# Two constant matrices built on VectorE instead of transferred, and the parameter columns moved from SyncE's queue to ScalarE's

## The chip, the cores and the metric

One program runs on all eight cores of one Trainium2 chip. Each core computes 64 of the 512 positions of the output and does the projection of keys and values for all positions itself, so that no core waits for another. The metric is the device time of one execution in microseconds, which is the time of the slowest core. Lower is better.

## What is computed

One decoder layer at width 1024 over 512 positions, in fp32. Cut to what matters here:

```python
mod = silu(c) @ w_ada + b_ada                      # six vectors of 1024
h = rmsnorm(x, g_mix) * (1 + sc_m) + sh_m
proj = h @ w_in                                    # queries, keys, values of both head groups
o_a = moba_attention(qa, ka, va, tab_a)            # 8 heads
o_b = nsa_attention(qb, k_cmp, v_cmp, k_s, v_s, k_w, v_w, gates, tab_b)   # 8 query heads, 2 KV groups
x = x + gt_m * (concat(o_a, o_b) @ w_out)
h = rmsnorm(x, g_ffn) * (1 + sc_f) + sh_f
x = x + gt_f * ((silu(h @ w_gate) * (h @ w_up)) @ w_down)
```

`k_cmp` is the compressed key, which goes through an RMS norm over its 64 elements; the second `rmsnorm` needs the sum of squares of each row of x over all 1024 columns.

## The kernel before, in words

The kernel is written by hand, engine by engine: each engine has its own list of instructions, and semaphores order them between engines. A transfer is an instruction in the list of the engine that issues it. SyncE (SP) issues nearly all weights, in the order in which they are used; GpSimd (POOL) issues the `ada_l` slabs for the later modulation vectors; ScalarE (ACT) issues a few small ones.

The work in order of time:

- The start. SP issues x in four transfers of 512 KB (`xs`, `s_x[0..3]`), with the parameter columns `par` (128 x 87) behind the first of them. Then come the first slab of `w_ada` (`main`), the shape constants `shp` (128 x 417), and in turn slabs `wraw` of the key and value weights and further slabs `main`. ACT issues the bias table `relS` and the one-hot matrix `onehS`, then computes `silc` = silu(c) out of `par`, loads the table of Sqrt and squares the eight pieces of x (L476), two to each transfer. VectorE (DVE) adds the squares (L717), TensorE (PE) sums them over partitions (L1031).
- Stage 1. In eight steps kk PE computes one slab of the modulation (`rows`, L1012) and its columns (`columns`, L1019), DVE and ACT form the normalised and modulated h in a high and a low part (`prepare`, L727 to L740), split the weights in the same way (L486, L747), and PE multiplies (L1057, L1078). `rows(e)` waits for the slab `main` of number e and releases its slot for the slab e + 4.
- Stages 2 and 3 finish the key and value projection; PE also does the queries, the gates and the compression MLP (`hidden`, L1221). The fourth step of `hidden` releases the slot into which SP then loads the last slab of `w_out` and, behind it, the first FFN weights.
- Attention, output projection, the FFN (L1344, L1364), the result.

`shp` holds side by side the 128 x 128 identity `ident`, the matrix `blk1` (ones where row and column lie in the same half of 64), the matrix `pairm` (ones where row and column agree modulo 64), a mask of 32 columns and a selector column. `ident` is used by all transposes. `blk1` is used once, by L1264 (the sum of squares of the compressed key). `pairm` is used once, in two matmuls at L1317 (the sum of squares of the two halves of a row of x).

Of the kernel before, what the change touches and what calls it, by code (L numbers as in the profile page):

```python
# [22 lines left out]
ALU = mybir.AluOpType  # L23
# [3 lines left out]
P = 128  # L27
# [35 lines left out]
C_BLK = C_FAR + 8  # L63
N_COLS = C_BLK + 8
G_QA, G_KA, G_QB, G_KSL, G_KWN, G_KCMP = range(6)
S_ID, S_BLK, S_PAIR, S_MASK = 0, 128, 256, 384
S_SEL = S_MASK + NC
S_W = S_SEL + 1
V_GTM, V_SCF, V_SHF, V_GTF = range(4)
# [7 lines left out]
def layer(nc, xT, cols, shc, oneh, rel, off, gain, ada_e, ada_l, wkv1, wkv2, wq, w1, wo, gu0, gu1, dn,  # L77
# [5 lines left out]
    with ExitStack() as top:  # L83
# [8 lines left out]

        par = sb("par", [P, N_COLS])
        shp = sb("shp", [P, S_W])
        ident, blk1 = shp[:, S_ID:S_ID + P], shp[:, S_BLK:S_BLK + P]
        pairm = shp[:, S_PAIR:S_PAIR + P]
        ones = sb("ones", [P, TOK])
        eps = sb("eps", [P, 1])
        silc = sb("silc", [P, KD])
# [67 lines left out]
        with ExitStack() as c:  # L167
# [39 lines left out]
        s_par, s_shc, s_rel, s_gl, s_w2, s_off, s_gff, s_bvd = map(  # L207
            sem, "par_in shc_in rel_in gl_in w2_in offs_in gff_in bias_dram".split())
# [19 lines left out]
            sem, "R_built gelu_done hidT_psum hidT_evac kc_psum kc_evac kc_ss kc_std kc_normed".split())  # L228
        s_sc, s_cm, s_cx, s_pc, s_pcT, s_pce, s_cch = map(
            sem, "c_scores c_masked c_exp c_probs c_probsT c_probsT_evac c_chain".split())  # L230
        s_S, s_L, s_E, s_rec, s_Psc, s_T, s_PTe, s_pvA, s_pvB, s_mixA, s_mixB = map(
            sem, "S_psum logits exp_done rec_done P_scaled PT_psum PT_evac moba_psum nsa_psum moba_mix nsa_mix"
            .split())
# [89 lines left out]
        @block.sync  # L323
        def _(sp):
            for i in range(4):
                sp.dma_start(xs[:, 2 * i:2 * i + 2, :], xT[i]).then_inc(s_x[i], 16)
                if i == 0:
                    sp.dma_start(par[:, :], cols).then_inc(s_par, 16)

            def keyval(w):  # L330
                if KD <= w < KD + 2:

                    sp.wait_ge(s_bvp, 1)
                elif w >= 4:
                    sp.wait_ge(s_wlo, raw_free(w))
                sp.dma_start(raw_slot(w), wkv1[w] if w < KD else wkv2[w - KD]).then_inc(raw_sem(w)[0], 16)

            def mainw(j):
                if j >= 4:
                    sp.wait_ge(s_used, j - 3)  # L340
                src = ada_e[j] if j < I_Q else wq[j - I_Q] if j < I_C else w1[j - I_C] if j < I_O else wo[j - I_O]
                sp.dma_start(main[:, main_slot(j), :], src).then_inc(s_m[main_slot(j)], 16)

            def next_offset(v):

                sp.wait_ge(s_lc, KD * (v - 1) + 1)
                offset(v)

            def offset(v):
                sp.dma_start(offs[0:1, :], off[v:v + 1, :]).then_inc(s_off, 16)  # L350

            mainw(0)
            sp.dma_start(shp[:, :], shc).then_inc(s_shc, 16)
            keyval(0)
            mainw(1)
            keyval(1)
            sp.wait_ge(s_init, 1)
            offset(0)
            for kk in range(2, KD):
                mainw(kk)  # L360
                keyval(kk)
            keyval(KD)
            keyval(KD + 1)
            for j in range(4):
                mainw(I_Q + j)
                if j == 0:
                    next_offset(1)
                else:
                    keyval(KD + 2 * j)
                    keyval(KD + 2 * j + 1)  # L370
            for j in range(4):
                mainw(I_C + j)
                if j == 2:
                    next_offset(2)
                keyval(2 * KD + j)
            for j in range(4):
                keyval(2 * KD + 4 + j)
            for j in range(4):
                mainw(I_O + j)
                if j == 2:  # L380
                    next_offset(3)

            def ffn(f):
                kind, i = order_f[f % NS]
                if f >= NS:
                    sp.wait_ge(s_fu, f - NS + 1)
                elif kind == "w":
                    sp.wait_ge(s_used, I_O + 1 + i)
                elif kind == "a":
                    sp.wait_ge(s_lc, 30 + 2 * i)  # L390
                elif kind == "z":

                    sp.wait_ge(s_pw, N_KV if i % 2 else 2 * KD + 4)
                elif i == 0:

                    sp.wait_ge(*dict(c=(s_kc, 1), m=(s_pvA, 1), n=(s_pvB, 1))[kind])
                if f < N_F - 1:
                    sp.dma_start(f_slot(f)[:, 0:f_width(f)], f_src(f)).then_inc(f_sem(f)[0], 16)
                else:
                    for i, s_ in enumerate((f_sem(f)[0], s_last)):  # L400
                        sp.dma_start(f_slot(f)[:, D * i:D * i + D], f_src(f)[:, D * i:D * i + D]).then_inc(s_, 16)

            for f in range(N_F):
                ffn(f)
            result(sp, 0)
            sp.wait_ge(s_out, 64)
# [55 lines left out]
        def _(act):  # L462
            act.dma_start(relS, rel).then_inc(s_rel, 16)
            act.dma_start(onehS[:, 0:BVW], oneh).then_inc(s_rel, 16)
            act.wait_ge(s_par, 16)
            nc.scalar.activation(silc[:, :], par[:, C_C:C_C + KD], ACT.Silu).then_inc(s_silc, 1)

# [47 lines left out]
            for b in range(2):  # L515
# [3 lines left out]
                for g in range(2):  # L519
# [3 lines left out]
                    i = nc.scalar.activation(kcE[h, b, :], e[:, 1 - g, :], ACT.Copy)  # L523
# [49 lines left out]
            for g in range(2):  # L573
                h = slice(64 - 64 * g, 128 - 64 * g)
                i = nc.scalar.activation(Kst[h, g, :, 0:SEQ // 2],
                                         KEX_BANK[h, :].rearrange("p (b m) -> p b m", b=2), ACT.Copy)
# [32 lines left out]
            for v in range(4):  # L609
                i = nc.scalar.activation(qbd[64:P, v, :, 64:P],  # L610
                                         view(MISC[64:P, 0 if v == 0 else 64:512], [[P, 4], [1, TOK]]),
                                         ACT.Copy, scale=gv[64:P, v:v + 1])
# [64 lines left out]
            for c in range(2):  # L677
                c_ = slice(256 * c, 256 * c + 256)
                act.wait_ge(s_x1, c + 1)
                i = nc.scalar.activation(h2[:, 0, c_], x1[:, c_], ACT.Square, accum_out=small[:, 16 + c:17 + c])  # L680
# [20 lines left out]
        def _(dve):  # L701
            STT = nc.vector.scalar_tensor_tensor
            TT = nc.vector.tensor_tensor
            dve.wait_ge(s_par, 16)
            nc.vector.tensor_scalar(bg[:, :], par[:, C_BSC:C_BSC + KD], 1.0, None, ALU.add).then_inc(s_pre, 1)
            g_ = lambda i: par[:, C_GAIN + i:C_GAIN + i + 1]
# [12 lines left out]
            def rows_out(e):  # L719

                dve.wait_ge(s_used, e + 1)
                nc.vector.tensor_copy(mrow, MISC[:, 256:512]).then_inc(s_mrow, 1)
# [87 lines left out]
            cp.then_inc(s_bvs, 1)  # L810
            prepare(0)
            rows_out(1)

            for kk in range(1, KD):
                prepare(kk)
# [186 lines left out]
        def _(pe):  # L1002
# [238 lines left out]
            for kk in range(KD):  # L1241
                w = 2 * KD + kk
                pe.wait_ge(s_wlo, w + 1)
                for t in range(4):
                    if kk == 0:
                        pe.wait_ge(*((s_ev1, 3), (s_qev, 1), (s_ev2, 1), (s_ev2, 2))[t])
                    mm = tokens(P3_BANK[t], w, t, 0)
                    if kk == KD - 1 and t < 3:
                        mm.then_inc(s_pp, 1)
                mm.then_inc(s_pw, 1)  # L1250
                if kk < 4:
                    hidden(kk)
                    if kk == 2:
                        reduce_late(V_SCF, ADA)
                elif kk == 4:
                    pe.wait_ge(s_gelu, 1)
                    for ht in range(2):
                        mm = nc.tensor.transpose(MISC[:, P * ht:P * ht + P], hidn[:, P * ht:P * ht + P], ident)
                    mm.then_inc(s_hT, 1)
                elif kk == 5:  # L1260
                    compressed()
                elif kk == 6:
                    pe.wait_ge(s_kce, 2)
                    MM(MISC[:, 416:416 + NC], blk1, kcw[:, 2, :], start=True, stop=True).then_inc(s_kcs, 1)  # L1264

            def project(half):
# [46 lines left out]
            project(1)  # L1313

            pe.wait_ge(s_x1s, 1)
            for c in range(2):
                mm = MM(ps[7][:, 0:1], pairm, small[:, 16 + c:17 + c], start=(c == 0), stop=(c == 1))  # L1317
            mm.then_inc(s_x1p, 1)
# [55 lines left out]
def shape_constants(core):  # L1374
    shc = np.zeros((P, S_W), np.float32)
    i = np.arange(P)
    shc[:, S_ID:S_ID + P] = np.eye(P)
    shc[:, S_BLK:S_BLK + P] = i[:, None] // 64 == i // 64
    shc[:, S_PAIR:S_PAIR + P] = i[:, None] % 64 == i % 64
    first = (TOK * (core + 1) + CS * np.arange(NC)) % SEQ  # L1380
    q = TOK * core + i % 64
    hidden = (first + CL - 1 > q[:, None]) | (first + CL > SEQ)
    shc[:, S_MASK:S_MASK + NC] = np.where(hidden, NEG, 0.0)
    shc[::32, S_SEL] = 1.0
    return shc, (~hidden.all(axis=1)).astype(np.float32)
# [92 lines left out]
```

## Time and profile before

| | us |
|---|---|
| time, median of 3 runs | 270.19 (269.82 to 271.27) |
| time of the profiled execution | 269.95 |
| its span, slowest core (core 0) | 267.6 |
| spans of the eight cores | 264.5 to 267.6 |

The profiled execution took 269.95 us and its slowest core spans 267.6 us from the first to the last instruction, so 2.35 us lie around the span. Everything below is on core 0 where no other core is named.

### The profile page before, as it was taken

What the parts mean: (1) busy time and instruction counts of PE and PEld (TensorE: products, weight loads), DVE (VectorE), ACT (ScalarE), POOL (GpSimd) and SP (SyncE); (2) the same over time, 40 slices, a digit from 0 to 9 for tenths busy, and PEclk for the clock granted to TensorE, in tenths of its full rate; (3) what the DMA queues carried; (4) which work ended last, traced back from release to release, by engine and by line L of the source; (5) the groups of instructions that cost most, each with busy time, mean ns of one, the idle gap of its engine ahead of it and who ended that gap; (6) DMA issues with size and microseconds to landing.
All of it is one profiled execution on the core that took longest, in us unless ns stands there. A gap on an engine that the chain in (4) does not pass through costs nothing.

```text
span 267.6 us, 3381 instructions; the slowest of 8 cores (264.5 to 267.6 us)
## 1 busy us (share of the span) xinstructions
PE 228.5 (85%) x1304; PEld 135.3 (51%) x1304; DVE 125.6 (47%) x224; ACT 91.0 (34%) x181; POOL 32.8 (12%) x54
## 2 busy tenths in 40 slices
PE   2358999998989999899999997698399999996664
PEld 0046777765855568666688554343233333453332
DVE  0526476675717984864565888940740101010002
ACT  5423223322654239694234754632400000000000
POOL 6004000040000761300111000200000000000000
PEclk9999999999999999999999999999689999999999
DMA  7999999999999999999869999999999999999992
GB/s 159 302 319 333 313 327 329 325 314 324 326 319 343 328 322 314 317 296 319 290 239 281 323 329 337 339 334 345 323 322 363 315 331 345 326 345 336 349 330 73
DMA packets 18035, 83.66 MB, mean 313 GB/s; under 512 B 2349, under 2 KB 3022, under 8 KB 12132
## 3 DMA queue, kind: packets, MB, share of 16 engines
q1 hardware_dynamic: 12552, 65.42, 74.7%
q0 software_dynamic: 4928, 17.63, 19.9%
q10 hardware_dynamic: 540, 0.40, 0.6%
q8 instruction: 10, 0.16, 0.2%
q14 instruction: 5, 0.04, 0.0%
HBM read 83.12 MB, written 0.33 MB: 312 GB/s over the span
## 4 chain that ended last, share of the span: by engine, by line
PE 57%; DMA 28%; DVE 6%; ACT 5%; issue 2%; SPq 2%; DVEq 0%
PE ps L1057 19%; DMA main<-ada_e_dram 16%; PE ps L1344 12%; DMA main<-dn_dram 12%; PE ps L1068 3%; PE ps L1221 3%; PE ps L1274 3%; PE ps L1078 3%; PE ps L1012 2%; PE ps L1132 1%; PE ps L1159 1%; PE ps L1170 1%; DVE acc_l L765 1%; PE ps L1141 1%; PE ps L1364 1%
## 5 line engine op out<-in xcount | busy, mean ns | idle before, releaser
L1057 PE MATMUL ps<-whi,hhi 128*128 128x512 f32 x96 | 40.0, 417 | 1.2 <-ACT VB L604 1.2
L1057 PE MATMUL ps<-whi,hlo 128*128 128x512 f32 x96 | 37.6, 392 | 0.0
L1057 PE MATMUL ps<-wlo,hhi 128*128 128x512 f32 x96 | 37.5, 391 | 0.0
L765 DVE SCALAR_TENSOR_TENSOR acc_l<-ring_a,silc,acc_l 128x1024 f32<-128x1024 f32 x24 | 32.7, 1364 | 1.6 <-DMA ring_a<-ada_l_dram 1.1
L486 ACT ACTIVATE whi<-wraw 128x512 fp32r<-128x512 f32 (+1 forms) x20 | 14.2, 713 | 31.3 <-DMA wraw<-wkv_dram 18.4
L1057 PEld LDWEIGHTS ps<-whi,hhi 128*128 128x128 f32 x96 | 18.0, 188 | 11.9 <-issue 6.9
L431 POOL DMA_DIRECT2D ring_a<-ada_l_dram x28 | 15.1, 550 | 69.1 <-DVE acc_l L765 40.6
L747 DVE TENSOR_TENSOR wlo<-wraw,whi 128x512 fp32r<-128x512 f32 (+1 forms) x20 | 17.1, 852 | 13.3 <-ACT whi L486 13.3
L1057 PEld LDWEIGHTS ps<-whi,hlo 128*128 128x128 f32 x96 | 18.0, 188 | 4.1
L1057 PEld LDWEIGHTS ps<-wlo,hhi 128*128 128x128 f32 x96 | 18.1, 188 | 3.1
L990 DVE TENSOR_TENSOR actn<-ps,sil 128x512 f32<-128x512 f32 (+1 forms) x3 | 1.9, 645 | 37.3 <-ACT sil L693 37.3
L1344 PE MATMUL ps<-ringz,xof 128*64 128x512 f32 (+1 forms) x64 | 14.6, 597 | 0.7 <-ACT xof L686 0.7
L997 DVE TENSOR_TENSOR h<-ps,mod 128x256 f32<-128x256 f32 x2 | 0.8, 420 | 26.5 <-PE ps L1364 26.5
L1012 PE MATMUL ps<-main,silc 128*32 128x256 f32 x128 | 10.3, 447 | 2.9 <-DMA main<-ada_e_dram 2.8
L647 ACT ACTIVATE PT<-ps 128x512 f32<-128x512 f32 x12 | 7.1, 597 | 15.0 <-PE ps L1141 15.0
L693 ACT ACTIVATE sil<-ps 128x512 f32<-128x512 f32 (+1 forms) x3 | 1.7, 561 | 29.4 <-PE ps L1344 29.4
L1364 PE MATMUL ps<-main,actT 128*64 128x256 f32 x64 | 7.8, 386 | 4.5 <-DMA main<-dn_dram 4.5
L1141 PEld LDWEIGHTS ps<-shp,L 128*128 128x128 f32 x48 | 5.3, 141 | 11.6 <-DVE L L927 7.3
L1141 PE MATMUL ps<-shp,L 128*128 128x128 f32 x48 | 7.4, 281 | 4.4 <-DVE L L927 3.4
L1344 PEld LDWEIGHTS ps<-ringz,xof 128*64 128x64 f32 x64 | 4.8, 150 | 9.0 <-issue 7.9
L497 ACT ACTIVATE hhi<-buf,sh 128x512 fp32r<-128x512 f32 x8 | 5.8, 725 | 10.2 <-DVE buf L737 10.2
L1068 PE MATMUL ps<-main,ho 128*64 128x512 f32 x32 | 7.7, 604 | 1.3 <-ACT VA L513 1.3
(195 smaller groups left out, 375.6 us busy)
## 6 DMA issues: line engine op xcount, KB each, us to landing
ring_a<-ada_l_dram POOLq DMA_DIRECT2D x28, 512.0 KB, 12.4
main<-ada_e_dram SPq DMA_DIRECT2D x8, 1024.0 KB, 23.2
main<-wq_dram SPq DMA_DIRECT2D x4, 1024.0 KB, 28.8
main<-w_dram SPq DMA_DIRECT2D x4, 1024.0 KB, 12.8
main<-wo_dram SPq DMA_DIRECT2D x4, 1024.0 KB, 9.1
ringz<-gu_dram SPq DMA_DIRECT2D x4, 1024.0 KB, 20.7
main<-gu_dram SPq DMA_DIRECT2D x4, 1024.0 KB, 20.8
main<-dn_dram SPq DMA_DIRECT2D x4, 1024.0 KB, 32.7
```

What stands on the lines that cost most here:

```text
L431: pool.dma_start(late_slot(h), ada_l[h]).then_inc(late_sem(h)[0], 16)
L486: nc.scalar.activation(split(0, w), raw_slot(w), ACT.Copy).then_inc(s_whi, 1)
L747: TT(split(1, w), raw_slot(w), split(0, w).bitcast(F32), ALU.subtract).then_inc(s_wlo, 1)
L765: ins = STT(acc_l[:, :], w_, s_, acc_l[:, :], ALU.mult, ALU.add)
L1012: mm = MM(MISC[q:q + 32, 256:512], view(silc[:, k:k + 1], [[0, 32]]), main[:, main_slot(e), 256 * k:256 * k + 256], start=(k < 4), stop=(k ...
L1057: mm = MM(bank[:, :], H[h][:, kk, P * t:P * t + P], split(p, w)[:, c0:c0 + 512], start=(kk == 0 and i == 0), stop=(kk == KD - 1 and i == 2))
L1068: mm = MM(Q_BANK[64 * a:64 * a + 64, :], ho[:, kk, :], main[:, main_slot(I_Q + j), c:c + HALF], start=(kk == 0), stop=(kk == KD - 1))
L1078: mm = MM(ps[b][:, :], split(w, kk)[:, P * b:P * b + P], H[h][:, kk, :], start=(kk == 0 and i == 0), stop=(kk == KD - 1 and i == 2))
L1141: mm = nc.tensor.transpose(T_BANK[t % 2][:, P * j:P * j + P], L[:, t % 4, P * j:P * j + P], ident)
L1221: mm = MM(MISC[64 * kv:64 * kv + 64, 0:256], R[:, kv, c, :, :].rearrange("p g n -> p (g n)"), main[:, main_slot(I_C + j), 512 * c4 + 256 * ...
L1344: mm = MM(ps[1 + 2 * (s % 2) + b][64 * a:64 * a + 64, 0:w], h2T[:, kk, :], f_slot(f)[:, c:c + w], start=(kk == 0), stop=(kk == KD - 1))
L1364: mm = MM(Y_BANK[b][64 * a:64 * a + 64, 0:256], actT[:, i, :], f_slot(f)[:, c:c + 256], start=(i == 0), stop=(i == N_HID - 1))
```

## The change

Three things:

1. `blk1` and `pairm` leave the transferred constants. `shp` shrinks from 417 to 161 columns. `blk1` is written by four memsets of 64 x 64 at the head of DVE's list. `pairm` is made of two additions of 128 x 64 out of `ident`, between DVE's second copy of modulation rows and the second `prepare`. A new semaphore `s_ones` counts the two, and PE waits for it ahead of the two uses.
2. The transfer of `par` moves from SP's list, where it stood behind the first part of x, to ACT's list behind `onehS`.
3. So x is issued in one run of four transfers.

```diff
-        ident, blk1 = shp[:, S_ID:S_ID + P], shp[:, S_BLK:S_BLK + P]
-        pairm = shp[:, S_PAIR:S_PAIR + P]
+        ident = shp[:, S_ID:S_ID + P]
+        blk1 = sb("blk1", [P, P])[:, :]
+        pairm = sb("pairm", [P, P])[:, :]
...
             for i in range(4):
                 sp.dma_start(xs[:, 2 * i:2 * i + 2, :], xT[i]).then_inc(s_x[i], 16)
-                if i == 0:
-                    sp.dma_start(par[:, :], cols).then_inc(s_par, 16)
...
             act.dma_start(onehS[:, 0:BVW], oneh).then_inc(s_rel, 16)
+            act.dma_start(par[:, :], cols).then_inc(s_par, 16)
             act.wait_ge(s_par, 16)
...
+            for a in range(2):
+                for b in range(2):
+                    i = nc.vector.memset(blk1[64 * a:64 * a + 64, 64 * b:64 * b + 64], float(a == b))
+            i.then_inc(s_ones, 1)
             dve.wait_ge(s_par, 16)
...
             rows_out(1)
+
+            dve.wait_ge(s_shc, 16)
+            for a in range(2):
+                i = TT(pairm[:, 64 * a:64 * a + 64], ident[:, 0:64], ident[:, 64:128], ALU.add)
+            i.then_inc(s_ones, 1)
...
                     pe.wait_ge(s_kce, 2)
+                    pe.wait_ge(s_ones, 1)
                     MM(MISC[:, 416:416 + NC], blk1, kcw[:, 2, :], start=True, stop=True).then_inc(s_kcs, 1)
...
             pe.wait_ge(s_x1s, 1)
+            pe.wait_ge(s_ones, 2)
```

What this does to the lists of instructions. SP's list at its start, before (-) and now (+); `cols_dram` is the source of `par` and `shc_dram` that of the constants:

```order
-L326 DMA xs<-xT_dram 128x1024
-L328 DMA par<-cols_dram 128x87
-L326 DMA xs<-xT_dram 128x1024 x3
+L325 UNCONDITIONAL_BRANCH
+L328 DMA xs<-xT_dram 128x1024 x4
 L342 DMA main<-ada_e_dram 128x2048
-L353 DMA shp<-shc_dram 128x417
+L353 DMA shp<-shc_dram 128x161
```

One transfer is gone from between the parts of x, and the constants are narrower; all others follow in the same order.

ACT's list at its start, before:

```order
L463 DMA KTb<-rel_dram 33x16
L464 DMA KTa<-oneh_dram 33x256
L466 ACT_TABLE_LOAD
L466 ACTIVATE silc<-par 128x8
L469 ACT_TABLE_LOAD
```

and now:

```order
L463 DMA KTb<-rel_dram 33x16
L464 DMA KTa<-oneh_dram 33x256
L465 DMA par<-cols_dram 128x87
L467 ACT_TABLE_LOAD
L467 ACTIVATE silc<-par 128x8
L470 ACT_TABLE_LOAD
```

The transfer of `par` stands ahead of ACT's first table load and of the activation that reads it (`KTb` and `KTa` are the tiles in which `relS` and `onehS` lie).

DVE's list around the second `prepare`, now:

```order
L746 SCALAR_TENSOR_TENSOR hlo<-buf,sh,hhi 128x512
L728 COPY mixT<-ps 128x256
L822 TENSOR_TENSOR pairm<-shp 128x64 x2
L733 SCALAR_TENSOR_TENSOR am<-ps,bg,par 128x1
L735 TENSOR_TENSOR sh<-ps,par 128x1
```

The two additions stand between the copy of the modulation rows and the instruction that waits for PE to turn them into columns; before, these two stood next to each other.

## Rows read from the trace of the kernel before

**Rows 1.** The page: busy time of each engine; DMA share in 40 slices.

```profile
PE 228.5 (85%) x1304; PEld 135.3 (51%) x1304; DVE 125.6 (47%) x224; ACT 91.0 (34%) x181; POOL 32.8 (12%) x54
DMA  7999999999999999999869999999999999999992
```

**Rows 2.** The page: DMA queues (packets, MB, share of 16 engines' span).

```profile
q1 hardware_dynamic: 12552, 65.42, 74.7%
q10 hardware_dynamic: 540, 0.40, 0.6%
```

**Rows 3.** The chain that ended last, core 0: start, length, what.

```profile
38.51 24.17 DMA main<-ada_e_dram
...
227.65 32.20 DMA main<-dn_dram
```

**Rows 4.** Timeline: `rows(7)` on PE, cores 0 and 2; last slab of `w_out` on SP, cores 0 and 2.

```profile
62.72 1.07 PE L1012 MATMUL ps<-main,silc 128*32 128x256 f32 x16 [1.28 <-DMA main<-ada_e_dram]
...
59.92 1.07 PE L1012 MATMUL ps<-main,silc 128*32 128x256 f32 x16 [0.41 <-DMA main<-ada_e_dram]
...
133.18 0.35 SPq L342 DMA_DIRECT2D main<-wo_dram  x1
...
130.34 0.35 SPq L342 DMA_DIRECT2D main<-wo_dram  x1
```

**Rows 5.** Windows: each engine's busy us (and instructions), PE clock, DMA share, GB/s.

```profile
4.00:5.00 1.00, 0.00 (x0) 0.00 (x0) 0.44 (x5) 0.44 (x2) 0.64 (x2) 1.00 0.89 144
5.00:6.00 1.00, 0.85 (x3) 0.26 (x4) 0.00 (x0) 1.00 (x1) 0.00 (x0) 1.00 0.77 115
6.00:7.00 1.00, 1.00 (x4) 0.34 (x3) 0.00 (x0) 0.99 (x4) 0.00 (x0) 1.00 1.12 213
...
16.00:62.00 46.00, 43.66 (x274) 31.31 (x274) 28.37 (x50) 14.05 (x24) 8.92 (x17) 1.00 0.99 323
...
134.00:137.00 3.00, 3.00 (x16) 2.45 (x15) 2.04 (x3) 0.89 (x3) 0.53 (x1) 1.00 0.24 93
137.00:260.00 123.00, 105.92 (x606) 52.56 (x606) 42.65 (x95) 30.75 (x64) 4.75 (x9) 0.97 0.99 332
```

**Rows 6.** DMA queues in the stretch 3.6 to 4.2 us (packets, MB, share).

```profile
q1 hardware_dynamic: 129, 0.09, 111.5%
q10 hardware_dynamic: 36, 0.03, 17.5%
```

**Rows 7.** Timeline of the start: SP's issues, ACT and DVE (wait and its end in brackets).

```profile
1.20 0.43 SPq L328 DMA_DIRECT2D par<-cols_dram  x1
1.42 0.30 ACTq L464 DMA_DIRECT2D KTa<-oneh_dram  x1
1.75 1.28 ACT L466 ACT_TABLE_LOAD   x1 [1.75 <-issue]
4.54 0.21 ACT L466 ACTIVATE silc<-par 128x8 f32<-128x8 f32 x1 [1.51 <-DMA par<-cols_dram]
6.17 1.13 ACT L476 ACTIVATE buf<-xs 128x512 f32<-128x512 f32 x2
9.28 1.15 ACT L476 ACTIVATE buf<-xs 128x512 f32<-128x512 f32 x2 [1.97 <-DMA xs<-xT_dram]
13.83 1.15 ACT L476 ACTIVATE buf<-xs 128x512 f32<-128x512 f32 x2 [1.91 <-DMA xs<-xT_dram]
```

**Rows 8.** Timeline of ACT on core 1: `silc`.

```profile
7.11 0.21 ACT L466 ACTIVATE silc<-par 128x8 f32<-128x8 f32 x1 [4.12 <-DMA par<-cols_dram]
```

**Rows 9.** PE's first use of the constants; DVE's second `prepare`; groups (busy, mean ns).

```profile
19.76 2.08 PE L1038 MATMUL ps<-shp,xst 128*128 128x128 f32 x8
...
29.50 0.22 DVE L727 SCALAR_TENSOR_TENSOR am<-ps,bg,par 128x1 f32<-128x1 f32 x1 [3.50 <-PE ps L1019]
L895 DVE TENSOR_TENSOR kcw<-kcw 128x32 f32<-128x32 f32 x1 | 0.2, 192 | 0.0
L941 DVE TENSOR_TENSOR cm<-cm,small 128x128 f32<-128x128 f32 x1 | 0.3, 292 | 0.0
```

**Rows 10.** Waits in the first 66 us (us in total, times, longest).

```profile
ACT whi L486 <- DMA wraw<-wkv_dram: 15.3, 5, 4.2
```

More of the change, by code:

```diff
@@ L65 @@
 G_QA, G_KA, G_QB, G_KSL, G_KWN, G_KCMP = range(6)
-S_ID, S_BLK, S_PAIR, S_MASK = 0, 128, 256, 384
+S_ID, S_MASK = 0, 128
 S_SEL = S_MASK + NC
@@ L230, in layer @@
             sem, "c_scores c_masked c_exp c_probs c_probsT c_probsT_evac c_chain".split())
+        s_ones = sem("ones_by_half")
         s_S, s_L, s_E, s_rec, s_Psc, s_T, s_PTe, s_pvA, s_pvB, s_mixA, s_mixB = map(
@@ L1377, in shape_constants @@
     shc[:, S_ID:S_ID + P] = np.eye(P)
-    shc[:, S_BLK:S_BLK + P] = i[:, None] // 64 == i // 64
-    shc[:, S_PAIR:S_PAIR + P] = i[:, None] % 64 == i % 64
     first = (TOK * (core + 1) + CS * np.arange(NC)) % SEQ
```

## The prediction

> **What bounds the kernel now.** I read the page first. PE is the busiest engine with 85% of the span, but the row of DMA shares has a 9 in nearly every slice [rows 1]. Either could be the bound, and the engine shares don't say which, so I took the chain of waits next. It has two long pieces that are transfers: one of 24.17 us that ends in stage 1, when the last slab of `w_ada` lands at 62.68 us, and one of 32.20 us that ends at 259.84 us, when a slab of the down projection lands [rows 3]. Both slabs had been issued long before. They stood in SP's queue behind megabytes of others, so they landed when the DMA engines had worked through the bytes ahead of them.
>
> The windows then show the kernel in three stretches. Up to 62 us the DMA engines are full (share 0.99, 323 GB/s from 16 to 62 us), and ACT waits 15.3 us in all for weight slabs: stage 1 is paced by bytes [rows 5, 10]. From 62 us to about 133 us PE is busy nearly all the time and no transfer stands in the chain. From 137 to 260 us the engines are full again (0.99, 332 GB/s) [rows 5].
>
> What links the stretches matters most here. On core 0 the DMA share falls to 0.24 in the window 134 to 137 us [rows 5]. SP could not issue more until PE had released the slots: the last slab of `w_out` goes out at 133.18 us. I compared two cores. On core 0 `rows(7)` starts at 62.72 us and that issue comes at 133.18 us, 70.46 us later; on core 2 it is 59.92 and 130.34 us, 70.42 us later [rows 4]. So the middle stretch is a fixed length of PE work, 70.4 us, hung on the moment at which stage 1's loads have landed. A transfer saved in the middle would be lost in the gap at 134 us, but one saved ahead of 62 us moves everything: `rows(7)` starts earlier, PE releases the slots earlier, and the full stretch up to 260 us begins earlier. On a core whose DMA never goes idle in between, the end is simply all bytes divided by the rate, and a saved byte counts too. Both kinds of core give the same rule: bytes taken from the start are worth their time at the DMA's rate, and little else is worth anything.
>
> **The narrower constants.** 256 columns of 4 bytes in 128 partitions leave the transfer: 131,072 bytes. Queue q1, on which all of SP's transfers lie, moved 65.42 MB in 74.7% of 267.6 us, which is 327 GB/s while it is served [rows 2]; 131,072 bytes at that rate are 0.40 us. At the 323 GB/s of stage 1 it is 0.41 us. The number of packets stays (128 rows of 644 bytes in place of 128 of 1,668), so if each packet had a fixed part, less would be saved. The trace does not show a packet of 644 bytes alone, but it bounds it: in the stretch 3.6 to 4.2 us q1 dealt with 129 packets, nearly all of them `par`'s of 348 bytes, in 111.5% of 0.6 us on 16 engines [rows 6]. That is 10.7 us of engine time, 83 ns each, while 1,668 bytes at 327 GB/s over 16 engines take 82 ns. So the lower bound of the gain is nothing (short packets cost as much as these), and the upper bound 0.41 us. I take 0.35 us: the 83 ns contain some 4 KB packets and fall in the slow stretch that follows, and I trust the full stretches more.
>
> **`par` on ACT's queue.** The same packets go through the same 16 DMA engines, now from q10 in place of q1. The question is whether they cost q1 anything there. In that stretch of 0.6 us the two queues together show 129%, which is more than the engines have, so packets of two queues overlap on one engine, and q10's 36 packets took 17.5% of 0.6 us on 16 engines, 47 ns each [rows 6]. If `par`'s packets overlap fully with x's, q1 gains what they take now beyond nothing, 1.115 x 0.6 = 0.67 us at most; if they don't, nothing. I take 0.15 us, nearer to nothing, as the full stretches show a share of 0.99 and none above 1 [rows 5]. The Trainium skill, "DMA: Bandwidth & Descriptors", section "Issuing engines are not separate DMA queues", says that transfers started by different engines run on the same 16 DMA engines and interleave, and that only the issuing time is saved; by that this term would be nothing and the sum 0.35 us, against up to 1.0 us by the overlap. Nothing in the forecast hangs on that sentence.
>
> SP saves its 0.43 us of issue [rows 7], so x's parts 2 to 4 and all behind go out 0.47 us earlier. The first part of x keeps the engines busy until about 3.6 us, where `par`'s packets begin, and by then three more are queued in either kernel [rows 6]. This is worth nothing, because the engines never wait for an issue there.
>
> ACT issues for about 0.3 us more (its row for `onehS`) ahead of its table load, which ends at 3.03 us and is followed by 1.51 us of waiting for `par` [rows 7]. Worth nothing while `par` lands after 3.4 us.
>
> **When `par` lands.** Now it lands at 4.5 us on core 0 and 7.1 us on core 1 [rows 7, 8]. It is late only if ACT's squares of the last part of x become late. From the start of `silc` to the first square are 1.63 us (4.54 to 6.17), six squares take 6 x 0.57 = 3.4 us, and the last part of x is there at 13.83 us: `par` may land as late as 13.83 - 1.63 - 3.4 = 8.8 us [rows 7]. Below, it could land at 4.5 + 0.55 (issued at 1.75 in place of 1.20) = 5.1 us. Above, if the queues take turns by whole transfers, `par` comes after the second part of x, which lands at 9.28 us, and its own time of up to 0.67 us: 9.9 us, 1.1 us too late. I take 7 us: late enough to be seen, too early to be felt.
>
> **The work on DVE.** Four memsets run before DVE's first wait, which lasts until `par` lands at 4.5 us; nothing is queued behind but that wait. The two additions of 128 x 64 cost between 0.19 us (128 x 32) and 0.29 us (128 x 128) each, 0.48 us together; behind them stands L727, before which DVE is idle for 3.50 us [rows 9]. Without that cover stage 1 would once be 0.5 us late. The new wait for the constants costs nothing: PE itself reads them from 19.76 us on [rows 9], and the additions stand behind a copy of what PE makes after that. PE's two new waits, in stage 3 and ahead of the FFN, are for things done in stage 1; a wait costs it some hundredths of a microsecond, and the second lies where the DMA queue, not PE, decides the end.
>
> **Sum.** 0.35 + 0.15 = 0.5 us less. The profiled execution took 269.95 us, which gives 269.45. The median of the runs shown is 270.19, 0.24 above it, and gives 269.7. I say **269.6 us**.
>
> **Rivals.**
>
> *Nothing is gained* (0.2). The short packets cost as much as the long ones, and `par`'s cost moves with it. For it speaks the 83 ns above. Or the slowest core of eight happens to lose elsewhere what it gained: the cores reach `rows(7)` between 59.92 and 62.72 us with the same program, a spread of 2.8 us, and the slowest counts. Time: 270.1 us.
>
> *The hole at the start closes* (0.13). From 4 to 7 us the DMA moves 144, 115 and 213 GB/s in place of 323 [rows 5]; that is (3 x 323 - 472) / 323 = 1.5 us lost, directly behind `par`'s short packets. If those packets in the middle of x are its cause, x in one run wins it back: 1.5 + 0.35 = 1.9 us, 268.2 us. Against it: the engines count as busy there (0.89, 0.77, 1.12), so packets are slow rather than missing, and the short packets still run at the same time, from the other queue.
>
> *`par` comes too late* (0.12). This is the rival on the slow side. The place is ACT's first activation, the point from which it decides is a landing after 8.8 us. Behind it wait silu, the table load and all squares, and through them PE's first sum. At 9.9 us the start is 1.1 us late; that would give 269.6 + 1.1 = 270.7 us if none of it is absorbed. If `par` is held back by one more microsecond of x, it is 2.1 us and 271.7 us. Against it: stage 1 is paced by loads that are already queued, so a late start is caught up while ACT waits 15.3 us for slabs [rows 10]. The Trainium skill, the same page, section "Queues, rings and completion order", has each DMA engine take turns between queues by whole packets, which may hold many rows. By that rule `par` would go behind the second part of x. The trace can be read that way: q10's 36 packets run in the stretch 3.6 to 4.2 us, together with `par`'s and when the first part of x is through [rows 6].
>
> **Chances.** Forecast 0.55, nothing gained 0.20, hole closed 0.13, `par` too late 0.12, of which most stays small. What a measurement of this kernel can tell from no change is about 0.5%, 1.35 us. The closed hole lies beyond that on the fast side, and a little of the forecast with it: faster 0.14. The late case passes it only in its worst form, and chance among cores adds some: slower 0.08. Same 0.78. The range leaves out those ends: low 268.3 (the closed hole's edge), high 270.9 (the late start unabsorbed and 0.2 of scatter). The forecast's own range is 269.2 (both upper bounds, 1.08 us off the median, rounded up) to 270.2.
>
> **What would show it in the new profile.** The transfer of `shp` has 80.5 KB. `rows(7)` on the slowest core starts about 0.5 us earlier than 62.72 us, and `w_out`'s last slab goes out still 70.4 to 70.6 us behind it. `silc` starts between 5 and 9 us on all cores and the last squares still wait for x. The hole from 4 to 7 us still has rates of 100 to 220 GB/s. L727 of the second `prepare` still waits for PE. I would be wrong if `silc` starts after 8.8 us and PE's first sum moves with it, if the hole is gone, or if the time between `rows(7)` and the issue of `w_out` changes.

## Result and the profile after

The changed kernel took **272.13 us** (median of 20 runs) beside 270.51 us for the kernel before in the same comparison: ratio **1.0047, 95% interval 1.0029 to 1.0065**. It is a little slower, and outside the range that was given. The ratio leaves out the executions of a slower state, in which some cores have a much lower clock, and so it is not the quotient of the two medians. The profiled execution took 270.53 us, and its slowest core, core 0 again, spans 268.4 us.

What the change did to the transfers is as described. From the page of the changed kernel (queue, packets, MB, share), then its transfers of constants and parameters (KB, us from issue to landing):

```profile
q1 hardware_dynamic: 12408, 65.25, 73.4%
q10 hardware_dynamic: 684, 0.45, 0.6%
...
shp<-shc_dram SPq DMA_DIRECT2D x1, 80.5 KB, 14.0
par<-cols_dram ACTq DMA_DIRECT2D x1, 43.5 KB, 8.8
```

q1 has 144 packets and 0.17 MB less than in [rows 2], q10 144 packets more. The last number is the one to stop at: `par` needs 8.8 us from its issue to its landing.

The chain of the changed kernel that ended last, core 0, begins with it (start, length, what):

```profile
1.74 8.84 DMA par<-cols_dram
10.60 0.21 ACT silc L467
10.83 1.28 ACT L470
12.12 0.20 ACT small L470
12.32 1.05 ACT buf L477 x2
13.47 0.70 DVE rsb L720
14.27 0.70 DVE rsb L723
...
18.95 0.14 issue
19.09 1.84 PE ps L1042 x8
20.92 1.86 PE ps L1023 x16
```

In the kernel before `silc` started at 4.54 us, and the squares waited for x three times [rows 7]. Now the squares wait for nothing but `par`. From the timeline of ACT:

```profile
10.60 0.21 ACT L467 ACTIVATE silc<-par 128x8 f32<-128x8 f32 x1 [7.19 <-DMA par<-cols_dram]
12.23 4.25 ACT L477 ACTIVATE buf<-xs 128x512 f32<-128x512 f32 x8
```

Eight squares run in one piece, since all of x is there. Over the eight cores `silc` starts at 9.5 to 11.0 us (before: 4.4 to 7.1), and `rows(1)` on average at 25.32 us (before: 22.95). The average of `rows(7)` is 61.26 us (before: 61.28).

DVE's new work is where it was put, and hidden (start, length; wait and its end in brackets):

```profile
0.82 0.42 DVE L708 MEMSET blk<- 64x64 f32 x4 [0.82 <-PEq L1482]
...
28.34 0.35 DVE L822 TENSOR_TENSOR pairm<-shp 128x64 f32<-128x64 f32 x2
31.08 0.22 DVE L733 SCALAR_TENSOR_TENSOR am<-ps,bg,par 128x1 f32<-128x1 f32 x1 [2.39 <-PE ps L1030]
```

The four memsets take 0.42 us, the two additions 0.35 us, and DVE still waits 2.39 us behind them.

The slabs of stage 1 and the release of `w_out`'s last slab on core 0 answer to [rows 4]:

```profile
62.16 1.07 PE L1023 MATMUL ps<-main,silc 128*32 128x256 f32 x16
...
134.37 0.33 SPq L342 DMA_DIRECT2D main<-wo_dram  x1
```

`rows(7)` has no wait ahead of it any more, and the distance is 72.2 us in place of 70.5. The windows of the changed kernel show a lower granted clock in that stretch, and in experiment 4, where the same kernel had the full clock, the distance is 70.6 us again. The windows of the changed kernel, core 0 (columns as in [rows 5]; PEclk is the third number from the end):

```profile
4.00:5.00 1.00, 0.00 (x0) 0.00 (x0) 0.00 (x0) 0.00 (x0) 0.64 (x2) 1.00 0.87 187
5.00:6.00 1.00, 0.00 (x0) 0.00 (x0) 0.00 (x0) 0.00 (x0) 0.00 (x0) 1.00 1.01 248
6.00:7.00 1.00, 0.00 (x0) 0.00 (x0) 0.00 (x0) 0.00 (x0) 0.00 (x0) 1.00 0.90 260
74.00:88.00 14.00, 13.15 (x79) 7.37 (x77) 8.07 (x13) 5.80 (x12) 0.00 (x0) 0.81 1.00 339
208.00:220.00 12.00, 12.00 (x50) 3.82 (x48) 0.69 (x1) 1.13 (x2) 0.00 (x0) 0.81 0.99 342
137.00:260.00 123.00, 113.31 (x610) 56.40 (x610) 43.02 (x96) 31.55 (x65) 5.28 (x10) 0.90 0.99 332
```

Two things are new. The clock granted to TensorE is 0.81 from 74 to 88 us and again in the FFN, where the kernel before had 1.00; over the whole span the cores have 0.940 to 0.947, before 0.981 to 0.987. And the chain's engines have changed places: PE 79%, DMA 3% of the span, where before they had 57% and 28%. So this profile alone suggests a tempting story, that the change lowers the clock. The experiments test it.

### The profile page after: what moved, and what is told of

It reads as the page before. It is cut to its first block, busy times and chain, and to the rows that moved or that the text cites. A ratio compares the mean times of both kernels' runs of the same rounds, so it can differ in the third digit from the quotient of the medians.

```text
span 268.4 us, 3389 instructions; the slowest of 8 cores (265.0 to 268.4 us)
## 1 busy us (share of the span) xinstructions
PE 236.8 (88%) x1304; PEld 139.2 (52%) x1304; DVE 124.6 (46%) x230; ACT 90.6 (34%) x181; POOL 31.6 (12%) x54
## 4 chain that ended last, share of the span: by engine, by line
PE 79%; DVE 8%; ACT 6%; DMA 3%; issue 2%; ACTq 0%; DVEq 0%
PE ps L1068 23%; PE ps L1357 17%; PE ps L1377 8%; PE ps L1089 4%; PE ps L1023 4%; DMA par<-cols_dram 3%; PE ps L1079 3%; PE ps L1232 3%; PE ps L1286 3%; DVE rsb L723 2%; PE ps L1143 1%; PE ps L1170 1%; PE ps L1181 1%; DVE acc_l L771 1%; PE ps L1152 1%
## 5 line engine op out<-in xcount | busy, mean ns | idle before, releaser
L1068 PEld LDWEIGHTS ps<-whi,hhi 128*128 128x128 f32 x96 | 18.3, 190 | 12.2 <-issue 7.1
L753 DVE TENSOR_TENSOR wlo<-wraw,whi 128x512 fp32r<-128x512 f32 (+1 forms) x20 | 16.3, 816 | 16.7 <-ACT whi L487 16.7
L1357 PE MATMUL ps<-ringz,xof 128*64 128x512 f32 (+1 forms) x64 | 17.3, 692 | 0.7 <-ACT xof L687 0.7
L1357 PEld LDWEIGHTS ps<-ringz,xof 128*64 128x64 f32 x64 | 5.4, 169 | 10.6 <-issue 9.5
L1035 PE MATMUL ps<-KTa,KTb 33*4 33x256 f32 x8 | 3.6, 622 | 7.8 <-DMA KTa<-oneh_dram 7.8
L1079 PE MATMUL ps<-main,ho 128*64 128x512 f32 x32 | 8.5, 658 | 0.9 <-ACT VA L514 0.9
## 6 DMA issues: line engine op xcount, KB each, us to landing
ring_a<-ada_l_dram POOLq DMA_DIRECT2D x28, 512.0 KB, 11.5
main<-wq_dram SPq DMA_DIRECT2D x4, 1024.0 KB, 25.3
```

The costliest lines, as they stand in the source:

```text
L753: TT(split(1, w), raw_slot(w), split(0, w).bitcast(F32), ALU.subtract).then_inc(s_wlo, 1)
L1068: mm = MM(bank[:, :], H[h][:, kk, P * t:P * t + P], split(p, w)[:, c0:c0 + 512], start=(kk == 0 and i == 0), stop=(kk == KD - 1 and i == 2))
L1079: mm = MM(Q_BANK[64 * a:64 * a + 64, :], ho[:, kk, :], main[:, main_slot(I_Q + j), c:c + HALF], start=(kk == 0), stop=(kk == KD - 1))
L1357: mm = MM(ps[1 + 2 * (s % 2) + b][64 * a:64 * a + 64, 0:w], h2T[:, kk, :], f_slot(f)[:, c:c + w], start=(kk == 0), stop=(kk == KD - 1))
```

## Experiments

**Theory A** as first stated: `par` lands late because it is the third transfer on ACT's queue, so the start is late, PE then runs through stage 1 without waiting, and as a consequence its clock falls. **Theory B**: the constants built on DVE are the cause. **Theory C**: x in one run, or other traffic, is the cause. Later came **D**, that only both parts together lower the clock, and **E**, that the low clock belongs to the chip on which the first comparison ran. Each ratio below is against the kernel before, measured on the same chip, with its 95% interval.

**1. Only `par` moved**, on the kernel before:

```diff
             for i in range(4):
                 sp.dma_start(xs[:, 2 * i:2 * i + 2, :], xT[i]).then_inc(s_x[i], 16)
-                if i == 0:
-                    sp.dma_start(par[:, :], cols).then_inc(s_par, 16)
...
             act.dma_start(onehS[:, 0:BVW], oneh).then_inc(s_rel, 16)
+            act.dma_start(par[:, :], cols).then_inc(s_par, 16)
```

> The kernel before with only the transfer of par moved to ACT's queue behind onehS; the constants are transferred as before. Theory A (par lands after 9.5 us, so silu and all squares of x are late, PE starts stage 1 some 2.5 us later and then runs through it without waiting for a slab, and in its place the granted TensorE clock falls later on): silu starts at 9.5 to 11 us on all cores, the mean clock of the cores is 0.94 and not 0.98, and the time is 0.5 to 0.8% above before (with no bytes saved, a little more than the changed kernel's 0.47%). Theory B (the constants made on VectorE are the cause): no difference to before, clock 0.98.

Measured: 1.0015 (0.9988 to 1.0042). `silc` starts at 10.5 to 11.5 us. The clock is 0.981 to 0.987. The timeline of ACT, core 4:

```profile
1.75 0.36 ACTq L463 DMA_DIRECT2D par<-cols_dram  x1
...
11.13 0.21 ACT L465 ACTIVATE silc<-par 128x8 f32<-128x8 f32 x1 [7.71 <-DMA par<-cols_dram]
```

The late landing comes from the queue alone, but the clock did not fall. The second half of theory A is refuted. The slowest core's time does not tell this kernel from the one before, but the mean span of all cores does: it is 0.50 +- 0.29 us longer.

**2. Only the constants changed**, `par` on SP's queue as before:

```diff
             for i in range(4):
                 sp.dma_start(xs[:, 2 * i:2 * i + 2, :], xT[i]).then_inc(s_x[i], 16)
+                if i == 0:
+                    sp.dma_start(par[:, :], cols).then_inc(s_par, 16)
...
-            act.dma_start(par[:, :], cols).then_inc(s_par, 16)
```

> The changed kernel with par back on SP's queue behind the first part of x: only the constants differ from before. Theory A: silu starts at 4.4 to 7.1 us as before, clock 0.98, and the time is 0 to 0.5 us below before (131,072 bytes less, 0.4 us). Theory B: clock 0.94 and 1.3 us above before.

Measured: 0.9973 (0.9947 to 1.0000), clock 0.980 to 0.987. Theory B falls. Over all eight cores the mean span is 0.34 +- 0.27 us shorter than before, which agrees with the 0.35 us of the forecast.

**3. `par` first on ACT's queue**, x still in one run, constants on DVE:

```diff
+            act.dma_start(par[:, :], cols).then_inc(s_par, 16)
             act.dma_start(relS, rel).then_inc(s_rel, 16)
             act.dma_start(onehS[:, 0:BVW], oneh).then_inc(s_rel, 16)
-            act.dma_start(par[:, :], cols).then_inc(s_par, 16)
```

> The changed kernel with par issued first on ACT's queue, ahead of relS and onehS, x in one run. Theory A with queues that take turns by whole transfers: par takes its turn beside the first part of x, so silu starts at 4 to 5 us on all cores, clock 0.98, time 0.3 to 1 us below before. Theory C (x in one run ahead of everything, or other traffic, makes the kernel slower whatever par does): time 1.3 us above before, clock 0.94.

Measured: **0.9962 (0.9941 to 0.9983)**, faster than before. Theory C falls. `silc` starts at 4.9 to 7.0 us, later on some cores than was expected, and the one-hot matrix is now last: core 0, ACT:

```profile
4.86 0.21 ACT L467 ACTIVATE silc<-par 128x8 f32<-128x8 f32 x1 [1.38 <-DMA par<-cols_dram]
```

and on PE, the product with the one-hot matrix in `KTa`:

```profile
9.42 3.57 PE L1035 MATMUL ps<-KTa,KTb 33*4 33x256 f32 x8 [9.42 <-DMA KTa<-oneh_dram]
```

Here too the third transfer on ACT's queue is the late one. Nothing near waits for the one-hot matrix.

**4. The changed kernel once more**, without an edit.

> The changed kernel, unaltered, measured once more beside the kernel before. Theory D (the low TensorE clock of 0.94 belongs to this kernel: it needs the late start together with the shorter constants, as neither alone showed it): clock 0.93 to 0.95 on all cores again, 0.3 to 0.6% above before. Theory E (the low clock belonged to the chip or the hour of the first measurement): clock 0.98, and the time is the sum of the two parts measured alone, 0.15% - 0.27% = -0.1%, within 0.3% of before.

Measured: 1.0004 (0.9986 to 1.0023), clock 0.978 to 0.987. `silc` starts at 10.6 to 12.3 us, later than in the first profile, and the chain has a transfer of the down projection in it again. So the kernel does not bring the low clock with it: theory D falls, E stands. On this chip the change costs nothing that can be measured (mean span of all cores +0.15 +- 0.27 us).

**5 and 6. Silu late without any change of queues**, on the kernel before and on the constants alone:

```diff
+        s_idle = sem("idle_done")
...
             act.wait_ge(s_par, 16)
+            for i in range(6):
+                nc.scalar.activation(acc_l[:, 0:512], view(par[:, 0:1], [[0, 512]]), ACT.Copy).then_inc(s_idle, 1)
+                act.wait_ge(s_idle, i + 1)
             nc.scalar.activation(silc[:, :], par[:, C_C:C_C + KD], ACT.Silu).then_inc(s_silc, 1)
```

> The kernel before with all transfers untouched, but six idle activations of 128 x 512 one after the other between the wait for par and silu, so that silu starts about 4.5 us later, at 9 to 12 us. What the late start costs by itself: the part that moves only par gave +0.15% with a late start; if the start is the whole of it, this gives the same, 0 to 0.4%, and clock 0.98. If the place of par in the queues has a share of its own (x in one run brings x earlier), this is slower than that kernel, by up to 1 us.

Measured: 1.0025 (1.0008 to 1.0042), clock 0.978 to 0.987, `silc` at 9.6 to 12.2 us. Core 0:

```profile
6.11 3.93 ACT L468 ACTIVATE acc_l<-par 128x512 f32<-128x512 f32 x6 [3.08 <-DMA par<-cols_dram]
10.05 1.28 ACT L470 ACT_TABLE_LOAD   x1
11.35 0.21 ACT L470 ACTIVATE silc<-par 128x8 f32<-128x8 f32 x1
```

The start is 5 us late (the idle activations cost a table load too), with SP's and ACT's queues as they were, and it costs 0.25%. This isolates the price of the late start: 0.7 us (0.2 to 1.1), of 5 us; in the mean span of all cores it is 0.35 +- 0.27 us. Moving `par` alone gave 0.15%, and 0.50 +- 0.29 us in the mean span, so no cost of the transfer's place beyond the late start can be seen.

> The constants made on VectorE, par on SP's queue as before, and silu 4.5 us late by the six idle activations. Theory D: late start and shorter constants are together, so the clock is 0.94 and the time 0.3 to 0.6% above before. Theory E: clock 0.98 and the time 0.1% above to 0.3% below before.

Measured: 1.0001 (0.9983 to 1.0019), clock 0.979 to 0.987. Late start and short constants together, without moving `par`: about the sum, +0.25% and -0.27%, and no low clock.

**7. `par` first on SP's queue**, ahead of x:

```diff
+            sp.dma_start(par[:, :], cols).then_inc(s_par, 16)
             for i in range(4):
                 sp.dma_start(xs[:, 2 * i:2 * i + 2, :], xT[i]).then_inc(s_x[i], 16)
...
-            act.dma_start(par[:, :], cols).then_inc(s_par, 16)
```

> The constants made on VectorE, par issued first on SP's queue, ahead of x, which follows in one run. Silu starts at 3.5 to 5 us on all cores; par's short packets then delay x by up to 0.5 us. If bytes are what counts, 0.3 to 0.5% below before, as with par first on ACT's queue (0.38%); clock 0.98.

Measured: 0.9985 (0.9962 to 1.0007). `silc` at 3.0 to 3.1 us on all cores, limited by the table load. The gain is less than expected, and not resolved from none: the expectation of 0.3 to 0.5% missed. `rows(1)` starts at 23.0 us on average, as before, so the earlier silu brought PE nothing.

**8. `par` second on ACT's queue**, between the bias table and the one-hot matrix:

```diff
             act.dma_start(relS, rel).then_inc(s_rel, 16)
+            act.dma_start(par[:, :], cols).then_inc(s_par, 16)
             act.dma_start(onehS[:, 0:BVW], oneh).then_inc(s_rel, 16)
-            act.dma_start(par[:, :], cols).then_inc(s_par, 16)
```

> The changed kernel with par issued second on ACT's queue, between relS and onehS. If the two queues take turns by whole transfers, a place further ahead on ACT's queue is one part of x less to wait for: silu started at 4.9 to 7.0 us with par first and at 9.5 to 12.3 us with par third; second it starts at 6.5 to 9.5 us, and onehS takes the late place (PE's first matmul at 9 to 11 us, where nothing waits for it). The time is then nearer to par first than to the changed kernel, 0 to 0.4% below before. If instead the queue ACT is simply slower or starts later, the place within it changes silu by the issue time alone, 0.3 us, and silu starts at 9.2 us or later.

Measured: **0.9950 (0.9928 to 0.9973)**, 266.29 us beside 267.51 us, on a chip where the kernel before is faster too. In the mean span of all cores it is 0.39 +- 0.29 us, no more than the constants alone gave, so that the second place is better than the first is not shown. `silc` starts at 6.8 to 8.9 us. Core 0, ACT:

```profile
8.89 0.21 ACT L467 ACTIVATE silc<-par 128x8 f32<-128x8 f32 x1 [5.36 <-DMA par<-cols_dram]
```

and on PE, the product with the one-hot matrix in `KTa`:

```profile
9.41 3.57 PE L1035 MATMUL ps<-KTa,KTb 33*4 33x256 f32 x8 [9.41 <-DMA KTa<-oneh_dram]
```

Place 1, 2 and 3 on ACT's queue give starts of silu at 4.9 to 7.0 (in experiment 9: 4.5 to 7.3), 6.8 to 8.9 and 9.5 to 12.3 us: each place costs some 2 to 3 us, where the issue of one more transfer takes 0.3 to 0.6 us. The packets themselves show the turns. On core 0 of the changed kernel, ACT's queue has 44 packets from 2 to 3 us, none from 3 to 4, and 3, 21, 24, 51, 65, 23 and 1 in the microseconds from 4 to 11, with packets of SP's queue beside them throughout. So the two queues take turns in pieces nearly as large as a transfer: the parts of x on SP's queue and the small ones on ACT's queue alternate. The engines do not do it in step, as `par`'s packets are spread over some 4 us. The Trainium skill, "DMA: Bandwidth & Descriptors", section "Queues, rings and completion order", has each engine drain a whole packet of one queue, made of several rows, before it goes to the next; the three places agree with it. Its section "Issuing engines are not separate DMA queues" has transfers of different issuers interleave on the same 16 engines. That agrees too: with only two small transfers ahead of it, `par` landed 8.8 us after its issue.

**9. The low clock.** Four kernels once more on one chip, each with a profile: the kernel before, the changed kernel, the constants alone (as in 2) and `par` first on ACT (as in 3).

> The kernel before, unaltered, with a profile of its own. On a chip that grants the full clock: 0.98, DMA at the end of the chain, ratio 1.000. On a chip that grants 0.94 as in the first measurement: TensorE and not the DMA is at the end of the chain, as in the profile of the changed kernel; ratio 1.000.

> The changed kernel beside the kernel before on one chip, each with its profile. Clock 0.98: within 0.2% of before, as in the second measurement (1.0004). Clock 0.94: if the chip's clock is the cause of the first result, 0.3 to 0.6% above before, and the kernel before has the same clock and the same end of the chain; if the clock is the kernel's, before has 0.98 on the same chip.

> The constants alone, once more. Clock 0.98: 0.2 to 0.3% below before. Clock 0.94: nothing is gained, since the end hangs on TensorE, or the same 0.2%, if the saved bytes count through the start of the last step of stage 1.

> The constants on VectorE and par first on ACT's queue, once more: 0.2 to 0.5% below before. Clock 0.94: 0 to 0.5% below, and in any case 0.3% or more below the changed kernel, as it has no late start.

This chip granted different clocks to its cores, and not the same ones in every execution. In the profiled execution of the kernel before (rows of its cores: span and mean clock):

```profile
core 0: 263.3 us, clock 0.978
...
core 4: 267.2 us, clock 0.939
```

and the windows of these two cores over the FFN:

```profile
190.00:262.00 72.00, 64.28 (x383) 28.20 (x383) 7.82 (x11) 4.66 (x7) 0.00 (x0) 0.95 0.93 317
...
190.00:262.00 72.00, 71.31 (x378) 30.79 (x379) 6.89 (x8) 5.25 (x8) 0.00 (x0) 0.82 0.93 318
```

The same program, in the same execution, has 0.95 on core 0 and 0.82 on core 4. On core 0 the chain has a slab of the down projection in it for 31.82 us; on core 4 it is PE from 190.82 to 262.71 us. So the kernel before has the low clock too, and then its end hangs on PE. The change does not bring it on: 110 of the 336 spans of the kernel before in this comparison have a mean clock below 0.96, and 24 of the 96 of the changed kernel. So much of theory E is shown; whether the first comparison lay on such a chip is taken up below.

In the profiled execution above the low clock covers one die, but it is not the die that has it. In all 74 executions of this comparison the two cores of a pair (0 and 1, 2 and 3, 4 and 5, 6 and 7) had the low clock together or not at all, and in 39 of them the two pairs of a die differed; one had 0.985 and 0.981, 0.936 and 0.939 on cores 0 to 3. The Trainium skill, "TensorE: Matmul & The Clock Gate", section "Seeing it yourself", tells of a limiter that takes a whole die to 13/16 of the full clock. The 0.81 of the windows above agrees with the size; the whole die does not agree with the pairs.

Because the clock differs so, the ratios of this comparison are wide (the kernel before against itself 1.0060, interval 1.0004 to 1.0115, which shows how little they can tell here; the changed kernel 1.0064, 0.9994 to 1.0134; the constants 1.0038, 0.9966 to 1.0110; for `par` first there is none). I grouped the cores of all executions by their own granted clock instead, and took mean spans; the last columns are differences to the kernel before with their 95% intervals:

| | clock 0.975 and more | clock 0.92 to 0.955 |
|---|---|---|
| kernel before, mean span | 263.23 us (220 cores) | 267.39 us (102 cores) |
| changed kernel | +1.37 +- 0.35 (72) | +0.86 +- 0.54 (20) |
| constants alone | -0.30 +- 0.27 (71) | -0.33 +- 0.29 (40) |
| `par` first on ACT | -0.96 +- 0.46 (31) | -0.10 +- 0.49 (16) |

At the same clock, the changed kernel is slower on this chip and the constants alone are not. The expectation for the changed kernel, within 0.2% of before at the full clock, missed: it is 0.5%. The late start costs 1.2 to 1.7 us here (changed kernel less constants alone), where it cost about 0.7 us or less on the chips of experiments 1 to 7.

Why the price differs can be seen in the starts of the slabs on PE, core 1: the kernel before, then the changed kernel.

```profile
22.00 1.07 PE L1012 MATMUL ps<-main,silc 128*32 128x256 f32 x16 [0.47 <-DVE sh L729]
...
40.29 1.07 PE L1012 MATMUL ps<-main,silc 128*32 128x256 f32 x16 [0.85 <-DMA main<-ada_e_dram]
47.13 1.07 PE L1012 MATMUL ps<-main,silc 128*32 128x256 f32 x16 [0.95 <-DMA main<-ada_e_dram]
...
59.05 1.07 PE L1012 MATMUL ps<-main,silc 128*32 128x256 f32 x16
```

```profile
24.74 1.07 PE L1023 MATMUL ps<-main,silc 128*32 128x256 f32 x16 [0.47 <-DVE sh L735]
30.46 1.07 PE L1023 MATMUL ps<-main,silc 128*32 128x256 f32 x16
...
59.46 1.07 PE L1023 MATMUL ps<-main,silc 128*32 128x256 f32 x16
```

Before, PE waits for slabs, and the six steps from `rows(1)` to `rows(7)` take 37.05 us. In the changed kernel they take 34.72 us with no wait for a slab: that is PE's own pace on this core, and no late start can be made up beyond it. Starting 2.74 us later, this core arrives 0.41 us later. It is one of the quick ones: with no wait for a slab on any core, four take 34.7 to 34.8 us and four 36.2 to 36.9, 35.6 us in the mean; the trace does not show why they differ. Over the eight cores `rows(1)` is 3.7 us later and `rows(7)` 1.6 us. A late start is free only as long as `rows(1)` + 35.6 us lies ahead of the landing of the loads. The loads allowed `rows(7)` at 61.3 us on average in the first profile of before, and at 59.6 us on this chip. `rows(1)` may thus start at 25.7 us there and at 24.0 us here; the changed kernel has it at 25.3 to 26.4 us on average, so it is up to 0.7 us late on the slower chips and 1.3 us or more on a chip like this one.

## Why the prediction was wrong, point by point

- *The narrower constants, 0.35 us.* Right in kind and size, as far as the intervals tell: -0.34 +- 0.27 us of mean span in experiment 2, -0.30 +- 0.27 and -0.33 +- 0.29 us in experiment 9. The rival that packets of 644 bytes cost as much as those of 1,668 does not fit this.
- *When `par` lands: "I take 7 us: late enough to be seen, too early to be felt".* **This step failed.** Silu, which starts as soon as `par` lands, started at 9.5 to 11.0 us, later even than the stated upper bound of 9.9 us on most cores, and in experiment 4 at up to 12.3 us. The text had the mechanism, turns by whole transfers, which the Trainium skill, "DMA: Bandwidth & Descriptors", section "Queues, rings and completion order", states by packets, and gave it 0.12; it should have carried the forecast. [rows 6] spoke for it: the one-hot matrix had gone together with `par`, when the first part of x was through. With two transfers ahead of it on ACT's queue, `par` stood in the third turn.
- *The point from which it is late, 8.8 us.* Mis-sized. I counted ACT's squares, at 0.57 us each, and left out DVE's additions, which take 0.79 us each and set the pace: from `silc` to PE's sum are 10.60 to 19.09, 8.5 us. Before, that sum started at 16.13 us on core 0, so 7.6 us was the limit there. Experiment 8 qualifies it: silu at 6.8 to 8.9 us started `rows(1)` at 23.1 us on average and `rows(7)` at 59.5 us, no later than the kernel before had it on the equally quick chip of experiment 9 (59.6), so no loss is seen.
- *"a late start is caught up while ACT waits 15.3 us for slabs".* **This step failed too**, and with it the forecast that a late `par` costs next to nothing. The start is made up only as far as PE has waits for slabs in stage 1: 0.25% were left of a start 5 us late (experiment 5), and 1.2 to 1.7 us on the chip with faster loads. I had read 15.3 us of ACT's waits [rows 10] as slack; but ACT runs ahead of PE, and only PE's own waits are slack. In the kernel before they sum, in the mean of the eight cores, to 2.5 us in the first profile and 2.2 us in experiment 9.
- *`par` on ACT's queue gives 0.15 us; x in one run closes the hole (a rival).* The hole did not close. Core 0 has 187, 248 and 260 GB/s from 4 to 7 us in place of 144, 115 and 213, but these are two chips and one core of eight. In the mean of the eight cores that stretch has 196 GB/s in the first profile of before and 192 in experiment 4, and on the chip of experiment 9 it has 216 before and 221 with the change. `par`'s short packets have gone to 7 to 10 us, and the low rates at 4 to 6 us have stayed, so those packets are not their cause. In experiment 3, where `par` was in time, the kernel gained 0.38% against 0.27% for the constants alone; the intervals overlap, so the 0.15 us is neither shown nor refuted.
- *`rows(7)` on core 0 about 0.5 us earlier.* It is 0.56 us earlier, by luck and not by the saved bytes: the two profiles come from chips of different DMA rate (below), and in the changed kernel PE's late start sets the time of `rows(7)`, not the loads.
- *From `rows(7)` to `w_out` 70.4 to 70.6 us.* Right at the full clock (70.5 to 70.6 us in the mean of the cores in experiments 1 to 7), and 72.2 us in the changed kernel's first profile, where the clock was 0.81 for 14 us. That a chip can grant such a clock, so that PE and not the DMA ends the kernel, stood nowhere in the prediction, though it had the range of one chip's runs only.
- *DVE's work hidden, the waits free.* Right: 0.42 and 0.35 us, both under waits.

What remains is the size of the first ratio. The clock of the kernel before in that comparison was not recorded, but the DMA's rate tells something of the chip. Core 0 from 16 to 60 us, the kernel before in its first profile, the changed kernel in its first profile, and the kernel before in experiment 9 (columns as in [rows 5], GB/s last):

```profile
16.00:60.00 44.00, 42.22 (x269) 30.48 (x270) 26.47 (x48) 13.08 (x22) 8.25 (x16) 1.00 0.99 323
...
16.00:60.00 44.00, 40.45 (x266) 29.30 (x266) 28.59 (x51) 13.40 (x23) 7.43 (x15) 1.00 1.00 330
...
16.00:60.00 44.00, 42.64 (x280) 30.42 (x284) 28.26 (x50) 13.99 (x24) 8.93 (x17) 1.00 1.00 330
```

In the mean of the eight cores these are 325.0, 330.4 and 330.0 GB/s; the profiles of experiments 1 to 7 lie at 324.6 to 326.6, those of 8 and 9 at 330.0 to 331.4, whatever the kernel. So the changed kernel's first profile comes from a chip with quick loads, like that of experiment 9, and the first profile of before from a slower one. On the two quick chips the kernel before took 266.2 to 269.0 us in the 23 executions in which all cores had the full clock. In the first comparison none of its 20 executions took less than 269.28 us. If they ran on the chip of the changed kernel, they had the low clock too; the late start then costs what it cost at that clock in experiment 9 (+0.86 +- 0.54 us, 0.3%), and 1.0047 agrees with that. If some ran on another chip, the ratio is in part one of chips: at the full clock on a slower chip the kernel before takes 270.0 to 270.2 us (medians of experiments 1 to 7), which fits 270.51 nearly as well. The record does not name the chip of these runs, so which of the two it was is argued and not shown. That the change costs 0.9 to 1.4 us on a quick chip and nothing measurable on the slower one is measured on one chip each (experiments 9 and 4).

## What to carry to other kernels

A transfer moved to a queue with little on it is not issued into a free lane: count in whole transfers what stands ahead of it on its own queue and what the other queue puts between, and put first the one on which something waits. The same edit with `par` first or second on ACT's queue was 0.4 to 0.5% faster than before instead of slower, most of it the constants' share.

Slack at the start of a pipelined stage is the sum of the waits of the engine that paces the stage, not of the engines that feed it; and it shrinks on a chip whose memory is quicker. A difference of clock between two profiles is first tested by running the old kernel again beside the new one, and the DMA's rate in a full stretch tells whether the two profiles are of like chips at all.

## What the runs showed of the hardware that was not expected

- The granted clock differs between chips, between pairs of cores of one die and from one execution to the next, for one and the same kernel: 0.985 or 0.94 as the mean of a core, with stretches at 0.81. On this kernel it is 263.2 against 267.4 us of span on the same chip.
- At full clock the mean span of the unchanged kernel was 266.1 and 266.2 us on two chips and 263.2 and 263.1 us on two others. That is 1.1%, more than any edit here was worth. The rate from 16 to 60 us differs in the same order, 325 against 330 to 331 GB/s.
